# Products placed behind their operands and banks, other priorities for copies and PSUM additions, and a later start for ten x tiles

### Which function is being tuned?

```python
def layer(x, pool_prev, ...):                       # one layer, d=1024, d_ff=2816
    h = rmsnorm(x, g_mix)
    proj = h @ w_in                                 # 1024 x 3584
    a, z = proj[..., :o1], gelu(proj[..., o1:o2])
    gate_a = sigmoid(proj[..., o2:o3])
    gate_b = sigmoid(proj[..., o3:])
    pa = pool_mixer(a)[:, -T:]                      # trailing window means, then @ w_pool
    sg, v = spatial_gating(z, w_s, b_s, g_v)
    merged = gate_a * (pa @ w_pool_out) + gate_b * (sg @ w_gmlp_out)
    x = x + merged @ w_out
    h2 = rmsnorm(x, g_ffn)
    x = x + (silu(h2 @ w_gate) * (h2 @ w_up)) @ w_down
    ...
y = rmsnorm(x, g_final)
```

### What was edited?

The scheduler's model gets a slack: a product with a priority above 900 (gates, branches, `w_out`, FFN) is placed no earlier than 200 ns after the bank it allocates comes free, and, where its last operation ahead is not on TensorE, 200 ns after each of those. In the gates, ScalarE's PSUM copies get a priority lower by 3 and VectorE's PSUM additions one lower by 3 (so they go first); the multiplications by the branch sums one higher by 2, and the final sums into `merged` one of 6 in place of 1. In `w_out`, the x tiles from the eighth in order on (10 tiles) are loaded once tile 10, the sixth, has landed, where they waited for the last block of `w_out`.

```diff
+PEM = 200.0
+CP = 3.0
+DP = 3.0
+MP = 2.0
+MG = 6.0
...
-                t = max(t, sorted(fb)[len(o.alloc) - 1])
+                t = max(t, sorted(fb)[len(o.alloc) - 1] + o.slack)
...
                     for p in q.preds:
                         if q.eng == 'pe' and ops[p].eng == 'pe':
                             rd = max(rd, ops[p].end)
+                        elif q.eng == 'pe':
+                            rd = max(rd, ops[p].done + q.slack)
                         else:
                             rd = max(rd, ops[p].done)
...
-            return P.add('pe', fn, reads=rd, writes=[out], dur=per * len(pairs), lat=140.0, prio=prio, after=after)
+            o_ = P.add('pe', fn, reads=rd, writes=[out], dur=per * len(pairs), lat=140.0, prio=prio, after=after)
+            o_.slack = PEM if prio > 900 else 0.0
+            return o_
...
(gate_unit)
-                    act(t1, v, AF.Copy, pr, n=WJ)
+                    act(t1, v, AF.Copy, pr - CP, n=WJ)
... (t2 and t3 alike)
-                    vtt(t, t, v, ALU.add, pr, WJ)
+                    vtt(t, t, v, ALU.add, pr - DP, WJ)
...
(merge_pair)
-                        act(t1, v, AF.Copy, pr + q, n=WJ)
+                        act(t1, v, AF.Copy, pr + q - CP, n=WJ)
... (t2 and t3 alike)
-                        vtt(t, t, v, ALU.add, pr + q, WJ)
-                        vtt(h, h, t, ALU.mult, pr + q, WJ)
+                        vtt(t, t, v, ALU.add, pr + q - DP, WJ)
+                        vtt(h, h, t, ALU.mult, pr + q + MP, WJ)
...
-                    vhh(merged[:, 2 * p + l, c], h[2 * i], h[2 * i + 1], ALU.add, pr + 1, WJ)
+                    vhh(merged[:, 2 * p + l, c], h[2 * i], h[2 * i + 1], ALU.add, pr + MG, WJ)
...
(w_out)
-                xload(t, 1950.0 + n_, [wo7])
+                xload(t, 1950.0 + n_, [x_dma[10]] if n_ > 6 else [wo7])
```

More of the change, by code:

```diff
@@ L1040, in hook @@
                 if w == 'P1':
-                    act(t1, v, AF.Copy, pr, n=WJ)
+                    act(t1, v, AF.Copy, pr - CP, n=WJ)
                 elif w == 'U2':
-                    act(t2, v, AF.Copy, pr, n=WJ)
+                    act(t2, v, AF.Copy, pr - CP, n=WJ)
                 elif w == 'U3':
-                    act(t3, v, AF.Copy, pr, n=WJ)
+                    act(t3, v, AF.Copy, pr - CP, n=WJ)
                 elif w == 'C21':
@@ L1098, in hook @@
                     if w == 'P1':
-                        act(t1, v, AF.Copy, pr + q, n=WJ)
+                        act(t1, v, AF.Copy, pr + q - CP, n=WJ)
                     elif w == 'U2':
-                        act(t2, v, AF.Copy, pr + q, n=WJ)
+                        act(t2, v, AF.Copy, pr + q - CP, n=WJ)
                     elif w == 'U3':
-                        act(t3, v, AF.Copy, pr + q, n=WJ)
+                        act(t3, v, AF.Copy, pr + q - CP, n=WJ)
                     elif w == 'C21':
```

### What did one profiled run look like?

The page is one execution under the profiler, slowest core; times in us unless marked ns, Lnnn a source line. Parts: engine busy times, 40 slices in busy tenths (PEclk is TensorE's granted clock), DMA queues, the critical chain, the costliest instruction groups (busy, mean ns, idle before and its releaser), DMA issues.

```text
span 760.5 us, 15076 instructions; the slowest of 8 cores (757.1 to 760.5 us)
## 1 busy us (share of the span) xinstructions
PE 738.4 (97%) x4771; PEld 425.0 (56%) x4771; DVE 581.4 (76%) x1304; ACT 376.5 (50%) x825; POOL 113.7 (15%) x185
## 2 busy tenths in 40 slices
PE   7999999999999998999999999999999999999995
PEld 3655455666666644446666664445666666654442
DVE  4789999998898875767567658975566666769986
ACT  3586756676667655675555541001555555432222
POOL 5244421010101011120220000000111110002121
PEclk9999999999999999999999999999999999999998
DMA  8998904040303399464695114850356532004662
GB/s 199 248 235 141 141 27 58 14 58 12 59 10 61 87 241 245 122 141 113 140 195 83 28 17 98 273 196 28 64 77 96 80 62 43 2 0 171 218 225 111
DMA packets 50974, 84.06 MB, mean 111 GB/s; under 512 B 24528, under 2 KB 24656, under 8 KB 50880
## 3 DMA queue, kind: packets, MB, share of 16 engines
q0 software_dynamic: 15984, 29.11, 25.3%
q1 hardware_dynamic: 34478, 53.39, 23.3%
q10 hardware_dynamic: 434, 0.60, 0.2%
HBM read 87.90 MB, written 19.49 MB: 141 GB/s over the span
## 4 chain that ended last, share of the span: by engine, by line
PE 81%; DVE 7%; issue 4%; DMA 3%; ACT 2%; POOL 1%; SPq 1%; DVEq 0%; POOLq 0%; ACTq 0%
PE ps L551 79%; DMA X<-xp 3%; DVE hT L583 2%; DVE X L583 1%; ACT junk L572 1%; DVE Pr L583 1%; POOL rs L698 1%; DVE Sx L597 1%; DVE X L591 1%; DMA hT<-Sx 1%; PE ps L1160 1%; SPq L616 1%; PE ps L733 1%; DVE ps L591 0%; ACT Fr L572 0%
## 5 line engine op out<-in xcount | busy, mean ns | idle before, releaser
L572 ACT ACTIVATE Fr<-ps 128x344 f32<-128x344 f32 (+2 forms) x456 | 205.0, 463 | 182.5 <-PE ps L551 143.0
L551 PE MATMUL ps<-hT,Rg 128*128 128x344 f16 x1440 | 242.6, 309 | 0.7 <-ACT Fr L572 0.7
L583 DVE TENSOR_TENSOR Fr<-Fr,ps 128x344 f32<-128x344 f32 (+2 forms) x356 | 174.8, 507 | 71.1 <-ACT Fr L572 41.8
L551 PE MATMUL ps<-Sx,Rg 128*128 128x344 f16 x1080 | 188.5, 309 | 0.9 <-DVE Fr L583 0.6
L551 PEld LDWEIGHTS ps<-hT,Rg 128*128 128x128 f16 x1440 | 138.3, 98 | 75.8 <-issue 8.5
L551 PEld LDWEIGHTS ps<-Sx,Rg 128*128 128x128 f16 x1080 | 102.5, 97 | 59.1 <-issue 11.0
L583 DVE TENSOR_TENSOR X<-X,ps 128x512 f32<-128x512 f32 (+2 forms) x131 | 85.7, 670 | 24.2 <-PE ps L551 19.3
L572 ACT ACTIVATE junk<-X 128x1025 f16<-128x1025 f32 (+3 forms) x43 | 43.9, 1022 | 85.3 <-DVE X L583 70.7
L616 POOL DMA_DIRECT2D Rg<-wpk x60 | 31.9, 533 | 359.5 <-PE ps L551 357.7
L551 PE MATMUL ps<-Mr,Pr 128*128 128x512 f16 x352 | 82.8, 379 | 1.0 <-DVE X L583 0.7
L698 POOL TENSOR_TENSOR rs<-ss,mhalf 128x1 f32<-128x1 f32 (+1 forms) x66 | 52.1, 790 | 203.0 <-ACT junk L572 202.8
(11 more groups left out here) (133 smaller groups left out, 684.2 us busy)
## 6 DMA issues: line engine op xcount, KB each, us to landing
Rg<-wpk POOLq DMA_DIRECT2D x60, 256.0 KB, 4.1
X<-xp SPq DMA_DIRECT2D x22, 512.0 KB, 16.4
X<-xd SPq DMA_DIRECT2D x18, 512.0 KB, 4.9
Mr<-wpk POOLq DMA_DIRECT2D x33, 256.0 KB, 6.0
yp<-X SPq DMA_DIRECT2D x14, 512.0 KB, 2.8
xd<-Pr SPq DMA_DIRECT2D x12, 512.0 KB, 4.6
Pr<-xp SPq DMA_DIRECT2D x10, 512.0 KB, 10.0
xd<-X SPq DMA_DIRECT2D x8, 512.0 KB, 3.5
```

The costliest lines, as they stand in the source:

```text
L551: ins = e.matmul(out=ap, lhsT=l, rhs=rr, start=(start and i == 0), stop=(stop and i == len(pairs) - 1), skip_group_check=more)
L572: return e.activation(out=P.r(out), in_=P.r(in_), func=func, scale=scale, **kw)
L583: return P.add(eng, lambda e: e.tensor_tensor(out=P.r(out), in0=P.r(a), in1=P.r(b), op=op), reads=[a, b], writes=[out], dur=vdur(n, per), ...
```

### How fast was the old version?

| what | value |
|---|---|
| time, median of 3 runs | 764.41 us (762.9, 764.41, 849.82) |
| the profiled execution | 762.06 us |
| its span on the slowest core | 760.5 us |
| spans of the 8 cores | 757.1 to 760.5 us |
| TensorE clock granted, mean of each core | 0.994 to 0.998 |
| VectorE busy | 581.4 us (76%) |
| ScalarE busy | 376.5 us (50%) |
| chain that ended last, by engine | PE 81%, DVE 7%, issue 4%, DMA 3%, ACT 2% |

### Faster or slower?

Run time went down by 0.58%.

| | before | after |
|---|---|---|
| median time | 763.08 us (8 runs) | 758.23 us (8 runs) |
| ratio | | 0.9942, 95% interval 0.9918 to 0.9965 |
| span of the slowest core, profiled execution | 760.5 us | 756.8 us |
| spans of the eight cores | 757.1 to 760.5 us | 745.9 to 756.8 us |
| granted clock, mean of each core | 0.994 to 0.998 | 0.990 to 0.996 |

The change makes the kernel 0.6% faster. The cores are now spread over 11 us where they stood within 3.5, and the slowest decides. Of every kernel here, the one before too, some executions are disturbed, with whole cores at a lower clock; the medians hold them, but they are left out of the ratios and of the times given for the slack alone.

The account below looks back on a forecast made before the run. The prediction took TensorE to bound the kernel throughout the gates, w_out and the FFN, busy 738.4 of 760.5 us. Gains of 1.8 + 0.9 + 0.8 = 3.5 us from 764.4 gave about 761 us, between 755 and 767.

Parts of the forecast that it names:

- 1.8 us for the gates: Gates and branches: 1008 matmuls times 3.6 ns give 3.6 us if operands and banks are always ready; half is booked.
- 0.9 us for the whole FFN: FFN: 1848 matmuls at perhaps 0.5 ns each win 0.9 us.
- 0.8 us more: w_out: the gain booked in the sum, with holding back the far x tiles put at 0.5 to 1 us.
- The mechanism: Gates, w_out and FFN: the change removes no arithmetic, only reorders work, and can win time inside TensorE's back-to-back stream.
- the fullest window of before: FFN: windows hold up to 273 matmuls in 40 us, 146.5 ns each, against 150.1 ns in the gate windows.
- Holding back the far x tiles may win 0.5 to 1 us: w_out: DMA is left to the first six x tiles, winning 0.5 to 1 us if the clock dip shrinks.
- a dip of the clock to shrink: w_out, window from 280 to 320 us: the clock falls to 0.96, a dip of about 1.6 us that might shrink.
- The prediction's strongest way to a slower time: w_out: seventh x tile starts after the sixth lands, load takes 10.0 us, TensorE idles some 5 us; total about 770 us.
- a product might wait for half buffers that return later: Gates: copies win over sigmoids and branch multiplications come later, so half buffers return later; no size given.

### Why was the prediction right, and where its terms were not?

**The size and direction held.** Forecast were 761 us from 764.4, a gain of 3.4 us by taking short waits out of TensorE's stream, within 755 to 767. Measured were 758.23 us against 763.08, a gain of 4.85 us. That the total came so close is in part luck: by stage, in the mean of the cores, 7.5 us were gained in the gates and behind the first FFN group, where 1.8 us for the gates and 0.9 us for the whole FFN had been booked, and 1.5 us were lost in `w_out` and the first FFN group, where 0.8 us more had been booked as a gain in `w_out`.

**The main cause is the slack of 200 ns.** With the slack alone the kernel took 756.5 and 756.8 us against 762.1 for the kernel before beside it; with the priorities alone it took 760.6, with the x tiles alone 764.1. It makes the model put another ready product in front of one whose operand or bank is only just due, and on the chip the short waits go. The starts of the matmuls show it: between two starts in the gates there were 52 pauses of 20 ns to 1 us beyond the spacing of back-to-back matmuls (145.8 ns for 344 columns), 5.6 us together, on the slowest core; after, 26 with 3.0 us. Behind the first FFN group there were 45 with 5.6 us; after, 5 with 0.8 us. The page had counted most of this as busy: of the 5.6 us in the gates it shows 1.1 as idle. The slack does two things in the model, it holds a product back from its banks and from its operands; which of the two wins the time was not tried, nor any margin but 200 ns.

**The mechanism was right, and the terms of the sum were too small.** The prediction booked 1.8 us for the gates, half of 3.6 us: 1008 matmuls times the 3.6 ns between the spacing of the gate windows (150.1 ns) and that of the fullest FFN window (146.5 ns). They gained 2.7 us (152.6 to 149.9, mean of the cores). It booked 0.9 us for the FFN, at 0.5 ns a matmul; the stretch behind the first group alone, with both parts of `w_down`, gained 4.8 us (290.6 to 285.8), and only the slack does this: with it alone the stretch takes 285.4 us, with the priorities alone 290.4, with the x tiles alone 290.7. The step that fell short is taking the fullest window of before, 273 matmuls in 40 us or 146.5 ns each, as the floor. The window still held waits: after, it holds 276. And the 273 count two matmuls that only reach in over its edges; by their starts 271 lie in it, 147.6 ns each, where matmuls back to back stand 145.8 ns apart in both kernels. So the fullest window had 1.8 ns a matmul to give, and the gate windows, 528 starts in 80 us, had 5.7 ns. The 0.5 ns a matmul booked for the FFN came from no row. The estimate also left `w_down` out.

The Trainium skill, page "TensorE: Matmul & The Clock Gate", section "Back-to-back issue gap", gives N/2.4 + 2.5 ns for the gap of single matmuls at the full clock, which is 145.8 ns as an estimate for 344 columns; the trace agrees, with 145.8 ns as the mean spacing of those that follow each other without a pause. The section adds that this formula over-counts for many columns in a stream with weight loads, with 131 ns measured for 512 columns; here every matmul has its weight load and those of 512 columns stand 216 ns apart, so the measurement decides for the formula.

**"Holding back the far x tiles may win 0.5 to 1 us" was wrong in sign.** The prediction expected the first six x tiles to get the DMA for themselves and a dip of the clock to shrink. With that part alone the kernel took 764.09 us, 0.28% more than before (interval 0.17 to 0.40%), and the products of `w_out` 63.0 us in place of 61.0. With the rest of the change there, taking this part out gives back 2.1 us of them (61.7 to 59.6). The prediction's strongest way to a slower time lay in the right stage but at the wrong wait: it feared that the seventh tile would come too late for its addition. Measured was a queue. Ten loads of 512 KB are let go within 7 us, a transposing DMA issued behind them lands after 14.5 us, ScalarE waits 4.9 us for the buffer that it frees, and TensorE 3.9 us for ScalarE and VectorE. The clock did not pay this back. In the mean from 280 to 320 us, with a part of that time at its lower level of 1.2 GHz, it was granted at 0.96 on three of eight cores before; after, at 0.96 on three and at 0.91 on one, and with the x tiles alone at 0.96 on five and at 0.91 on two.

**The copies' and additions' priority is a side matter.** The prediction feared that a product might wait for half buffers that return later. With the priorities alone the products of the gates took 153.1 us, 0.5 more than before, those of `w_out` 2.0 less and the first FFN group 1.1 more; the kernel took 760.63 us, 0.2% less than before (interval 0.10 to 0.33%).

**What ate the rest of the gain was not foreseen.** The mean span of the cores fell by 5.9 us (758.6 to 752.7), the slowest core's only by 3.7 (760.5 to 756.8). The difference is in the first FFN group, 125.1 to 125.8 us on every core before and 123.1 to 131.0 after. On the best core it is 2 us shorter; on the slowest TensorE waits twice and then runs at the lower clock. The products that read `Rg` there (the ring of weight buffers), on the slowest and on the fastest core (count; shortest/median/longest ns; first to last start):

```profile
L558 PE MATMUL ps<-hT,Rg x480: 306/309/494, 331.0 to 462.4; 128*128 128x344 f16 x160
...
L558 PE MATMUL ps<-hT,Rg x480: 306/309/309, 327.9 to 451.6; 128*128 128x344 f16 x160
```

And the slowest core's timeline around the wait, GpSimd issuing the load, then VectorE and TensorE:

```profile
370.08 0.53 POOL L625 DMA_DIRECT2D Rg<-wpk  x1
...
382.99 0.43 DVE L592 TENSOR_TENSOR Rg<-Rg 128x512 f16<-128x512 f16 x1 [5.51 <-DMA Rg<-wpk]
```

```profile
377.74 1.91 PE L558 MATMUL ps<-hT,Rg 128*128 128x344 f16 x12
383.56 0.74 PE L558 MATMUL ps<-Sx,Rg 128*128 128x344 f16 x4 [3.91 <-DVE Rg L592]
384.14 0.75 PE L558 MATMUL ps<-hT,Rg 128*128 128x344 f16 x4
386.58 2.45 PE L558 MATMUL ps<-Sx,Rg 128*128 128x344 f16 x8 [1.69 <-DVE Fr L592]
388.82 3.41 PE L558 MATMUL ps<-hT,Rg 128*128 128x344 f16 x12
```

A weight block issued at 370.08 us lands 12.7 us later, among five stores of 512 KB and two `w_down` blocks issued from 368.9 to 372.0 us. In the kernel before, on the same core, the block was as slow (issued 369.5, landed 382.1), and TensorE didn't stand still: the order that the slack gives asks for it sooner. How long the block takes then decides: on the four cores where it took 10.9 to 13.4 us TensorE stood for it, for 0.6 to 3.9 us, on the four with 9.3 to 10.7 us it did not. Two further runs bear on this. With the five stores tied to a later unit the block landed in 7.3 us and this wait went, though another came with the stores, at 395 to 401 us. With the slack left out for the products of this group alone, the order of the loads changed too: this block was issued before the first store and landed in 5.3 to 7.0 us, those of the next unit took up to 17.6 us, six of eight cores had no wait of over 1 us, the group took 127.0 us at most, and the kernel 754.82 us, ratio 0.9905 (0.9888 to 0.9921). So this run does not part the order of the products from that of the loads. The ratio of the whole change is 0.9942 (0.9918 to 0.9965); the intervals meet, so this repair is likely but not shown to be faster in the total. It was not run together with the x tiles put back. Which order without this late need would keep the 2 us that the slack wins here on the fastest core was not tried.

### What carries over to other kernels?

When an order of work is made by a model, let consumers on the bottleneck engine stand a little behind the moment at which their operands are due: 200 ns of margin took out 2.6 us of pauses in the gates and 4.8 us behind the first FFN group, in a kernel whose TensorE read 97% busy. Count by product, not by stretch, when an order changes. Judge the room by the spacing of matmul starts against that of matmuls back to back, not by idle time, and not by the count in a window, which takes in those at its edges. And look at what the same margin does where a transfer, not an engine, sets the time: a load of 256 KB took 3.7 us in front of the burst and up to 17.6 us in it here, a spread far beyond any such margin, and a part that releases many transfers at once delays whatever stands behind them on the queue (14.5 us for a transposing DMA).

### What did the runs show of the hardware?

- Busy time of matmuls contains short waits: it fell by 6.3 us in the mean of the cores with the same 4771 matmuls. The Trainium skill, page "Trainium Kernel Development and Optimization", section "Performance Expectations", calls matmul busy time a bad metric for the distance to the roofline; the trace agrees, with 97% of the span in both kernels.
- A late weight block can stop TensorE through work that doesn't read it: with the later stores VectorE waited 2.66 us for the load, the PSUM additions stood behind it, and TensorE waited 2.51 us for a copy behind those. The Trainium skill, page "Perfetto Trace Analysis", section "Tensor Engine Instruction (MATMUL, LD_WEIGHTS)", calls ScalarE and VectorE strict FIFO; the trace agrees, with the multiplication into `Pr` at 399.49 us, whose operands no engine had written since 396.8 us, starting only behind the weight sum at 399.14 us.
- The clock fell to 1.2 GHz for 6.8 us on the slowest core, from 385.0 us on, 1.4 us behind the end of a wait of 3.9 us and 0.1 us into one of 1.7 us; matmuls took up to 494 ns where they take 309 at 2.4 GHz. The fastest core, with one wait of 0.6 us in the first FFN group, stayed at 2.4 GHz.
- The cores of one kernel with one program differ by 11 us (745.9 to 756.8) without any difference in work. In the first FFN group, 123.1 to 131.0 us, how long one block took decides whether TensorE stood for it: 9.3 to 10.7 us on four cores, and it did not; 10.9 to 13.4 us on the other four, and it did.
